# Two transformer blocks on one core: seam work reordered on VectorE and ScalarE, and last tiles with the low products first

### What is the reference?

```python
# block 1
h = rmsnorm(x, pre_mix_g); proj = h @ w_in            # q, k, v of two attentions, forget gate
o_a = swa_sink_attention(...)                         # window of 128, ALiBi, sinks
o_b = forgetting_attention(q_b, k_b, v_b, log_f)      # logit += cumsum(log f)[t] - cumsum(log f)[s]
x = x + rmsnorm(concat(rmsnorm(o_a), rmsnorm(o_b)) @ w_out, post_mix_g)
u = causal_dwconv(rmsnorm(x, pre_ffn_g) @ w_up, conv_w, conv_b)   # D_FF 5632, gate and value
x = x + rmsnorm((gelu(gate) * val) @ w_down, post_ffn_g)
# block 2
proj = rms_norm(x, g_mix) @ w_in_2                    # dilated groups, block-sparse attention, two gates
mixed = sigmoid(g_a) * (ya @ w_branch_a) + sigmoid(g_b) * (yb @ w_branch_b)
x = x + mixed @ w_out_2
x = x + square(relu(rms_norm(x, g_mlp) @ w_up_2)) @ w_down_2      # width 8192
```

### Which lines change?

In the first attention stage the copy of the log gates (L2) and the cumulated row (L3) are placed one half-step earlier on VectorE, the first decay row (R1) directly behind the last read-out of round 0, and later rows at the end of their round. At the start of out1 one weight unit's split is issued in halves among the carried steps, and V moves half a step. Up1_0 spreads its convolutions over three rounds instead of two, and its splits of round 1 follow the read-outs; the norm's sums, spread and mean move with them. The unit ahead of up1_0 and in2 is split in parts around the norm. One more tile of the mixed activations is filled early in mix2, and the splits at the start of out2 are moved. The last tile of out1, of the last dn1, of out2 and of the last dn2 runs its low products into another bank (MB) first and the high ones into its own bank after.

```diff
-            if isinstance(it, int) and it == 0 and (st.name, p) == ("out2", 0):
+            if isinstance(it, int) and (st.name, it) in (("out2", 0), ("up1_0", 1)):
                 return "after"
...
+        APART = ("out1", f"dn1_{len(CHUNKS1) - 1}", "out2", f"dn2_{F2T // KT - 1}")
+
+        def apart(st, p, last):
+
+            return last and p == st.nm - 1 and st.name in APART
...
-            "in1": [("R1", 0, 1), ("S1", 0, 1), ("T0", 0, 1), ("E1", 0, 1), ("V", 1, 1), ("D1", 1, 1), ("O0", 1, 1),
+            "in1": [("L3", 2, 2), ("S1", 0, 1), ("T0", 0, 1), ("E1", 0, 1), ("V", 1, 1), ("D1", 1, 1), ("O0", 1, 1),
                     ("R0", 1, 0), ("S0", 2, 0), ("T1", 2, 1), ("E0", 2, 0), ("D0", 3, 0),
-                    ("O1", 3, 1)],
+                    ("O1", 3, 1), ("R1", 3, 3)],
...
-            "in1": ("in1", {1: ("P1",), 1.5: ("P2",), 2.5: ("P3",)}),
-            "out1": ("in1", {0: ("R1", "S1", "T0", "E1", "V"), 0.5: ("O0", "D1"), 1: ("sums1", "T1"), 1.5: ("spread1", "O1"),
+            "in1": ("in1", {1: ("P1", "L2"), 1.5: ("P2",), 2.5: ("P3",)}),
+            "out1": ("in1", {0: ("K0", "S1", "T0", "J0", "E1"), 0.5: ("O0", "V", "D1", "K1"), 1: ("sums1", "T1"), 1.5: ("spread1", "O1"),
...
-        UP_FIRST = ((),
-                    ("X0@0", "X1@0", "X2@0", "X3@0", "F0@0"),
-                    ("F1@0", "F2@0", "G0@0", "M1@0", "X0@1"),
-                    ("F3@0", "G2@0", "M3@0", "X1@1", "F0@1", "X2@1", "F1@1", "G0@1"))
+        UP_FIRST = (
+            ((), (), (), ()),
+            ((), ("X0@0", "X1@0", "X2@0", "X3@0", "F0@0"), ("F1@0", "F2@0", "G0@0", "M1@0"),
+             ("X0@1", "X1@1", "F3@0", "F0@1", "G2@0")),
+            (("X2@1", "M3@0", "F1@1", "G0@1"), ("X3@1", "M1@1", "F2@1"),
+             ("X0@2", "F3@1", "F0@2", "G2@1"), ("X1@2", "X2@2", "M3@1", "F1@2", "G0@2")))
...
-                for it in range(2):
+                for it in range(3):
                     for p in range(st.nm):
-                        for name in UP_FIRST[p] if it else ():
+                        for name in UP_FIRST[it][p]:
                             step(name[:2], int(name[3]))
                         mtile(st, it, p, False)
-                lo = 2
+                lo = 3
...
-        EARLY_TILES = {2: range(0, 10), 3: range(10, 14)}
-        LAST_TILES = range(14, KT)
+        EARLY_TILES = {2: range(0, 10), 3: range(10, 15)}
+        LAST_TILES = range(15, KT)
...
-                    if st.name == "up1_0" and isinstance(it, int) and it == 1 and (p, kk) in ((0, 4), (1, 1)):
-                        (norm_sums if p == 0 else norm_spread)(NORM_IN[st.name])
+                    if st.name == "up1_0" and isinstance(it, int) and it == 1 and (p, kk) in ((0, 6), (0, 13)):
+                        (norm_sums if kk == 6 else norm_spread)(NORM_IN[st.name])
...
+            def last_tile(st, it, p):
...
+                for kk in range(n):
+                    k, within, slot = at(kk)
...
+                    act = X[:, first_block + kk, :]
+                    h_w, l_w = (w[:, slot, within * P:(within + 1) * P] for w in (whi, wlo))
+                    one = mm(low, h_w, act[:, T:], kk == 0, False)
+                    end = mm(low, l_w, act[:, 0:T], False, kk == n - 1)
...
+                end.then_inc(low_mm, 1)
+                for kk in range(n):
+                    k, within, slot = at(kk)
+                    end = mm(high, whi[:, slot, within * P:(within + 1) * P], X[:, first_block + kk, 0:T],
+                             kk == 0, kk == n - 1)
+                end.then_inc(mt_done, 1)
...
+                if apart(st, p, last):
+
+                    act.wait_ge(low_mm, APART.index(st.name) + 1)
+                    act.wait_ge(ev_done, g - 1)
+                    act.activation(tmp[:, st.bank(p), :], MB[:, 0:T], ACT.Copy).then_inc(tmp_done, 1)
...
                 read_out(st, it, p)
+                if st.name == "in1" and p == 3 and isinstance(it, int) and it == 0:
+                    step("R1", 0)
                 if st.name == "up1_0" and first and p == 1:
                     fold(dve, NORM_IN[st.name], 3, 5)
-                if st.name == "up1_0" and first and p == 3:
                     norm(NORM_IN[st.name])
                 if when == "after":
-                    if (st.name, p) == ("out1", 1):
-                        splits(st, it, 0, last)
+                    if (st.name, p) == ("out2", 0):
+                        splits(ST["mix2"], KT - 1, 3, True)
...
+            def read_apart(st, it, p):
...
+                dve.tensor_tensor(og[:, p % 2, :], tile_of(dest, m), low, ALU.add).then_inc(done, 1)
+
+                dve.wait_ge(mt_done, g + 1)
+                dve.wait_ge(done, count)
+                dve.tensor_tensor(tile_of(dest, m), og[:, p % 2, :], high, ALU.add).then_inc(ev_done, 1)
...
-                elif name == "P2":
+                elif name in ("J0", "K1"):
+                    split(ST["out1"], 0, AHEAD, (int(name[1]),))
+                elif name == "L2":
                     dve.wait_ge(lf_mm, 1)
                     dve.tensor_copy(og[:, 0, :], SB[4][:, 0:T]).then_inc(lf_copy, 1)
-                elif name == "P3":
+                elif name == "L3":
                     dve.wait_ge(c_mm, 1)
                     dve.tensor_scalar(b_fox, SB[4][:, 0:T], cst("mB"), cst("cB"), ALU.mult, ALU.add).then_inc(c_done, 1)
...
                 for n in NORM_BEFORE.get(st.name, ()):
+                    split(st, 0, AHEAD, (0,))
                     norm(n)
-                    split(st, 0, AHEAD)
+                    if st.name == "in2":
+                        split(st, 0, AHEAD, (1, 2))
...
                     fill_mixed(LAST_TILES)
                     splits(ST["mix2"], KT - 1, 2, True)
-                    splits(ST["mix2"], KT - 1, 3, True)
```

More of the change, by code:

```diff
@@ L377, in build @@
         stored = sem("stored")
+        low_mm, low_step = sem("low_products"), sem("low_scaled")
         NORM_BEFORE = {"up1_0": (3,), "in2": (5,)}
@@ L552, in body @@
                     for name, pos, wrap in steps:
-                        if pos == p and (wrap == 0 or (wrap == 1 and not first) or (wrap == 2 and first)):
+                        if pos == p and (wrap == 0 or (wrap == 1 and not first) or (wrap == 2 and first)
+                                           or (wrap == 3 and not first)):
                             step(name, it - 1 if wrap == 1 else it)
@@ L579, in build @@
         block = ctx.enter_context(nc.Block())
+        last1, last2 = f"dn1_{len(CHUNKS1) - 1}", f"dn2_{F2T // KT - 1}"
         @block.sync
@@ L666, in _ @@
             for m in range(KT):
-                sp.wait_ge(x_done, m + 1)
+                if m < KT - 1:
+                    sp.wait_ge(x_done, m + 1)
+                else:
+                    sp.wait_ge(ev_done, ST[last2].g(3, 3) + 1)
                 sp.dma_start(out_d[:, m, :], x[:, m, :]).then_inc(stored, 16)
             sp.wait_ge(stored, 16 * KT)
-        EARLY_TILES = {2: range(0, 10), 3: range(10, 14)}
-        LAST_TILES = range(14, KT)
+        EARLY_TILES = {2: range(0, 10), 3: range(10, 15)}
+        LAST_TILES = range(15, KT)
         A_BASE = {"in1": 0}
@@ L685, in build @@
             n_a += KT
-        last1, last2 = f"dn1_{len(CHUNKS1) - 1}", f"dn2_{F2T // KT - 1}"
         NORMS = [("x", D), (0, N_SWA * HD1), (1, N_FOX * HD1), (0, D), ("x", D), (0, D), ("x", D), (0, D)]
@@ L738, in mtile @@
                     return
+                if apart(st, p, last):
+                    last_tile(st, it, p)
+                    return
                 carried(0, st, it, p, step)
@@ L819, in blocks, with at @@
                         one.then_inc(unit_used, 1)
+            def last_tile(st, it, p):
+                g = st.g(it, p)
+                X = input_of(st, p)
+                first_block = 8 if st.name == "out1" else 0
+                n = st.mtiles[p]
+                low = MB[:, 0:T]
+                high = accumulator(st, it, p)[:, 0:T]
+                pe.wait_ge(ev_done, g - 1)
+                def at(kk):
+                    k, within = divmod(st.start[p] + kk, st.blocks)
+                    return k, within, (st.ubase + k) % W_SLOTS
+                for kk in range(n):
+                    k, within, slot = at(kk)
+                    if within in (0, st.half):
+                        pe.wait_ge(lo_done, st.piece(it, k, 0 if within == 0 else 1) + 1)
+                    act = X[:, first_block + kk, :]
+                    h_w, l_w = (w[:, slot, within * P:(within + 1) * P] for w in (whi, wlo))
+                    one = mm(low, h_w, act[:, T:], kk == 0, False)
+                    end = mm(low, l_w, act[:, 0:T], False, kk == n - 1)
+                    if within == 0:
+                        one.then_inc(unit_used, 1)
+                end.then_inc(low_mm, 1)
[4 more added lines that the diff above has]
+                end.then_inc(mt_done, 1)
             in2_turned = [0]
@@ L871, in norm_sums @@
                 pe.wait_ge(*ACC_DONE[n])
```

(77 more changed lines are left out.)

### What did one profiled run look like?

How to read it: one execution, slowest core, us unless ns; L and a number is a source line. 1 busy time by engine, 2 the same in 40 slices (tenths; PEclk the granted TensorE clock), 3 DMA queues, 4 the chain that set the end, 5 groups by cost and what they waited for, 6 DMA issues and landing times.

```text
span 2593.5 us, 44219 instructions
## 1 busy us (share of the span) xinstructions
PE 2548.4 (98%) x14592; PEld 2239.3 (86%) x14592; DVE 1782.7 (69%) x2957; ACT 1287.3 (50%) x2372; POOL 249.1 (10%) x298
## 2 busy tenths in 40 slices
PE   7999999999999999999999999999999999999999
PEld 6788787888888888889999988888888888888888
DVE  7777788875886788776555556667576665665664
ACT  6566554444444444556556565546454444444442
POOL 0000113310330133100000000000100000000000
PEclk9999999999999999999999999999999999999999
DMA  6444444555555555546555545556455555555553
GB/s 232 157 154 156 162 146 163 190 182 194 181 181 191 189 184 184 189 135 198 176 177 168 179 134 189 189 185 209 164 198 191 180 191 183 188 184 191 181 190 134
DMA packets 163926, 463.59 MB, mean 179 GB/s; under 512 B 18107, under 2 KB 37471, under 8 KB 163807
## 3 DMA queue, kind: packets, MB, share of 16 engines
q1 hardware_dynamic: 163134, 459.91, 53.8%
q0 software_dynamic: 672, 2.11, 0.3%
HBM read 459.81 MB, written 2.14 MB: 178 GB/s over the span
## 4 chain that ended last, share of the span: by engine, by line
PE 81%; DVE 9%; ACT 4%; issue 3%; DMA 2%; POOL 0%; SPq 0%; DVEq 0%; ACTq 0%; POOLq 0%
PE G L697 72%; PE SB L697 8%; DVE wlo L1346 3%; ACT y L1146 1%; ACT whi L1074 1%; DVE wlo L1339 1%; DVE y L1524 1%; PE MB L697 1%; DMA raw<-in_out 0%; DMA raw<-in_in 0%; PE SB L1004 0%; DMA x<-in_xT 0%; ACT y L1153 0%; ACT whi L1065 0%; DVE og L1605 0%
## 5 line engine op out<-in xcount | busy, mean ns | idle before, releaser
L697 PE MATMUL G<-hS,whi 128*128 128x512 f32 x3712 | 1310.3, 400 | 21.9 <-DVE wlo L1346 12.6
L697 PE MATMUL G<-hS,wlo 128*128 128x256 f32 x3712 | 1006.2, 281 | 0.0
L1346 DVE TENSOR_TENSOR wlo<-raw,whi 128x1024 fp32r<-128x1024 f32 (+3 forms) x790 | 900.3, 1180 | 103.2 <-ACT whi L1074 88.5
L697 PEld LDWEIGHTS G<-hS,whi 128*128 128x128 f32 x3712 | 688.5, 189 | 177.1 <-DVE wlo L1346 14.3
L1074 ACT ACTIVATE whi<-raw 128x1024 fp32r<-128x1024 f32 (+3 forms) x790 | 752.4, 998 | 75.5 <-DMA raw<-in_mix 30.0
L697 PEld LDWEIGHTS G<-hS,wlo 128*128 128x128 f32 x3712 | 703.4, 189 | 20.7 <-DVE hS L1754 0.3
L697 PE MATMUL G<-aS,whi 128*128 128x512 f32 x1952 | 682.7, 399 | 1.9 <-DVE og L1418 1.7
L1129 ACT ACTIVATE tmp<-G 128x256 f32<-128x256 f32 x374 | 142.9, 382 | 897.1 <-PE G L697 897.0
L697 PE MATMUL G<-aS,wlo 128*128 128x256 f32 x1952 | 525.3, 281 | 0.0
L697 PEld LDWEIGHTS G<-aS,whi 128*128 128x128 f32 x1952 | 358.3, 188 | 80.7 <-DVE og L1418 2.7
L697 PEld LDWEIGHTS G<-aS,wlo 128*128 128x128 f32 x1952 | 368.5, 189 | 13.5 <-DVE aS L1609 0.3
(11 more groups left out here) (170 smaller groups left out, 1847.7 us busy)
## 6 DMA issues: line engine op xcount, KB each, us to landing
raw<-in_up SPq DMA_DIRECT2D x304, 512.0 KB, 4.6
raw<-in_dn SPq DMA_DIRECT2D x160, 512.0 KB, 4.6
raw<-in_in SPq DMA_DIRECT2D x192, 256.0 KB, 3.4
raw<-in_in SPq DMA_DIRECT2D x64, 512.0 KB, 4.4
raw<-in_out SPq DMA_DIRECT2D x64, 512.0 KB, 4.8
raw<-in_dn SPq DMA_DIRECT2D x64, 448.0 KB, 4.0
raw<-in_mix SPq DMA_DIRECT2D x64, 384.0 KB, 3.1
raw<-in_mix SPq DMA_DIRECT2D x64, 320.0 KB, 3.3
```

Of the source, the lines that this page charges most:

```text
L697: return pe.matmul(o, w, m, start=start, stop=stop, skip_group_check=False)
L1346: dve.tensor_tensor(wlo[:, slot, a * P:b * P], raw[:, h0 % RAW_SLOTS, 0:(b - a) * P], whi[:, slot, a * P:b * P].bitcast(F32), ALU.subtract ...
```

### What were the times without the change?

| | value |
|---|---|
| median of three runs | 2593.4 us |
| the profiled execution's own time | 2595.32 us |
| its span | 2593.5 us |
| TensorE busy | 2548.4 us (98%) |
| VectorE busy | 1782.7 us (69%) |
| ScalarE busy | 1287.3 us (50%) |
| GpSimd busy | 249.1 us (10%) |
| granted TensorE clock, mean | 0.998 |
| TensorE on the chain that ended last | 81% |

### What did the forecast say?

The prediction took TensorE, busy 98% of the span, to bound the kernel; its terms 5 + 2 + 6 + 1.5 + 2 made 16.5 us, about 15 if some returned as new waits, so 2578 us, range 2569 to 2588.

### Did it help?

Faster: a run takes 0.65% less time than it did.

The changed kernel takes 2577.88 us (median of four runs, 2576.25 to 2580.23), against 2594.1 us of the kernel before beside it. The ratio is 0.9935, with a 95% interval of 0.9923 to 0.9946: 16.9 us less, give or take 3 us.

What follows compares the result with a forecast made beforehand.

Steps and rivals of the forecast that it cites:

- The first attention round: First attention round: log gates' copy and cumulated row ahead of the splits, decay row fetched earlier; about 5 of 5.8 us back.
- The later rounds: Attention rounds after the first: the prediction named no gain for them.
- the start of out1: Start of out1, where the weighted-value step and the splits move: about 2 us back.
- The first up stage: up1_0: three rounds, with splits behind the read-outs, recover most of some 8.7 us lost: about 6 us.
- The read-outs at the seam into out2: Read-outs such as those of the seam into out2 hold 3.2 us of waits: about 1.5 us back.
- The four last tiles: Four last tiles take their low products first: about 3 us, say 2 after the extra weight loads.
- as much at three norms: Part of the last tiles' term: the 0.8 us saved at the kernel's end is saved at three norms too.

### Why the prediction held in its total while three of its terms missed

The prediction was 2578 us; the kernel takes 2577.88 us, a ratio of 0.9935 (0.9923 to 0.9946), 16.9 us less. The main cause: work on VectorE and ScalarE was put in another order, so that what TensorE waits for no longer stands behind weight splits, or behind additions that could come later. With the first up stage (up1_0) alone put back the kernel took 2582.69 us (0.9956 of before), 4.8 us more than the changed one; with the attention stage alone put back (the copy of the log gates, the cumulated row and the additions of the decay row) 2585.87 us (0.9964), 8.0 us more. The edits at the seam into out2 and the splitting of units in parts ahead of a norm were not put back alone.

The first attention round. The prediction gave it 5 us, because the copy of the log gates and the cumulated row move ahead of the splits and the decay row is fetched earlier. It gave 5.4 us. With only these two steps put back the kernel took 2582.62 us and the round 6.1 us more: the row was ready at 59.95 us and not at 53.65, and VectorE stood idle 5.6 us for its transfer. The step was right. Its size holds a part that the prediction did not count: behind the wait of 4.25 us for the copy of the turned weights the kernel before ran at a low clock (window, granted clock 0.66), worth 0.34 x 5 = 1.7 us, most of it inside this round.

```profile
...
72.00:77.00 5.00, 4.04 (x17) 3.01 (x18) 3.23 (x5) 4.98 (x15) 0.00 (x0) 0.66 0.15 48
...
```

Against it stands a new wait of 1.25 us in this round of the changed kernel, for another output of VectorE.

The later rounds. The prediction gave them nothing and the start of out1 2 us. Together they gave 4.3 us: about 2.9 in the six later rounds (read-outs 3.60 us earlier at their start and 6.48 at their end) and 1.4 at the start of out1. This term was mis-sized. The prediction took the decay row for a matter of its first transfer. But its four additions, 1.2 us of VectorE, stood at the start of every later round, ahead of the copy of the turned weights. Put back there, at the start of out1 and in the first round, they made this stretch 5.3 us longer: 3.8 in the six rounds, some of it perhaps a low clock at their start, and 1.5 at the start of out1. With the additions left in their new place and only the log gates' copy and the cumulated row put back it was 0.4 us longer. No wait of TensorE in these rounds had shown it: the list of waits held only those of the first round. At the start of out1 the prediction named the wrong step: with the weighted-value step and the splits in their new places and only the additions put back, that part took 51.4 us, as before the change (51.3), against 49.9.

The first up stage. The prediction gave 6 of an estimated 8.7 us lost; it gave 8.1. The term was mis-sized because it held back for a VectorE that is nearly full, and once the same work was spread out, TensorE waited no more than 0.5 us at a time for it. The prediction also saw only part of the mechanism. It named the rounds and the order of splits and read-outs, and did not name the norm. In the kernel before, ScalarE copied the norm's spread at 411.80 us behind two splits that waited for their transfers, and GpSimd waited 8.0 us for it. That made most of the first of the two waits of TensorE for read-outs: with the whole stage put back this wait was 2.15 us, with the norm alone left in its earlier place 0.75. With the norm alone put back the stage took 2.0 us more, with rounds and order alone 4.9 us, of which 1.7 us was a lower clock; with all of it 5.5 us, at full clock. The remaining 2.6 us of the 8.1 are put down to the clock: behind the two waits the kernel before ran two windows of 5 us at 0.73 and 0.68, worth 3.0 us.

In the trace of the kernel before, ScalarE's splits at 408.77 and 410.84 us each followed an idle time for a transfer, and the copy came right behind them at 411.80 us, though TensorE had made the spread at 405 us. The Trainium skill, "TensorE: Matmul & The Clock Gate", under the architectural detail of its Part 1, says that ScalarE and VectorE take their instructions strictly first in, first out; the trace agrees.

The read-outs at the seam into out2. The prediction counted 3.2 us of waits for read-outs, 1.7 of which stood at the start of out1, and expected 1.5 us back. The one wait of this kind at the seam, in the kernel before, is gone in the changed one:

```profile
...
1790.19 0.50 PE L697 MATMUL G<-hS,whi 128*128 128x512 f32 x1 [1.51 <-DVE og L1418]
...
```

Yet from the last tile of mix2 to the last plain tile of out2 the two traces take as long, 93.12 and 93.04 us. The difference is the clock: it was full there in the kernel before and fell to 0.71 over 5 us in the changed one. Of the seven profiles with the changed code at this place, four had no fall, and they took 91.62 to 91.95 us; the three with one took 93.01 to 93.20. So the term was right at full clock, about 1.5 us, and lost to a low clock in the changed kernel's own profile. That the fall comes in some executions only was in no term of the prediction.

The four last tiles. The prediction gave 2 us: 0.8 at the end and as much at three norms, less the extra weight loads. With these tiles computed as all others the kernel took 2577.57 us, no more than with them. The traces show 0.65 us at the end, 0.4 us behind out1, and nothing behind dn1 and out2. The step that failed is "as much at three norms". Behind out2 TensorE went on to the next stage's products without a wait, with these tiles apart or not, so an earlier read-out could give nothing; behind dn1 its waits, 0.5 to 0.6 us for the norm's factor and 1.3 us for the low halves of the activations, were the same both ways, and why was not settled.

That the total came so near is in part luck. The later rounds and out1 gave 2.3 us more than forecast and the up stage 2.1 more; the seam into out2 gave 1.4 less in this profile, and the last tiles 1.0 less. The stretches sum to 19.7 us, more than the 16.5 us of the prediction's sum and the 15 it then went by; the measured ratio makes it 16.9 us. Some of the 19.7 is the clock's: the low windows named above cost the kernel before some 4.7 us (1.7 + 3.0) and the changed one 1.5, and such falls differ from run to run.

### What carries over to other kernels?

Before adding buffers for a wait, look at what stands ahead of the awaited instruction on its own engine: a small copy behind two splits that waited for transfers came 6 to 7 us after its input was ready here (411.80 against 405 us), and GpSimd, the convolutions and TensorE waited for it in turn. Work in the loop's critical order can cost in every round even where the list of waits shows nothing (here some 0.5 us a round for four additions); compare the starts of the same tile in two traces to find it. A wait that vanishes is worth what the stretch loses in length, so measure the stretch between two fixed points and not the sum of waits, and compare the granted clock of both before calling the result the edit's.

### What did the runs show of the hardware?

The clock behind a short wait is not the same from run to run. At the start of out2 the changed kernel and the one with the up stage put back, whose code there is the same, had the same two waits. The timelines of TensorE, first the changed kernel:

```profile
...
1758.38 0.39 PE L712 MATMUL G<-hS,wlo 128*128 128x256 f32 x1 [0.94 <-DVE hS L1863]
1760.22 0.76 PE L712 MATMUL G<-hS,whi 128*128 128x512 f32 x1 [1.23 <-DVE wlo L1421]
...
```

Then the kernel with the up stage put back:

```profile
...
1764.94 0.38 PE L711 MATMUL G<-hS,wlo 128*128 128x256 f32 x1 [0.94 <-DVE hS L1863]
1766.83 0.47 PE L711 MATMUL G<-hS,whi 128*128 128x512 f32 x1 [1.27 <-DVE wlo L1420]
...
```

The windows around these waits (granted clock third from the right), in the same order:

```profile
...
1758.00:1763.00 5.00, 3.39 (x11) 2.72 (x12) 4.40 (x7) 3.93 (x5) 0.00 (x0) 0.71 0.30 97
...
```

```profile
...
1764.00:1769.00 5.00, 2.79 (x16) 2.25 (x16) 3.90 (x7) 4.52 (x6) 0.00 (x0) 1.00 0.18 51
...
```

With waits alike to 0.04 us, one run fell to the lower level for part of the window (a mean of 0.71 between the levels of 1.2 and 2.4 GHz) and the other stayed at the full one; from the last tile of mix2 to the last plain tile of out2 they took 93.04 and 91.62 us. All profiles at this place, with TensorE's waits and the granted clock of 5 us around the second of them:

| what the kernel has | waits, us | granted clock | mix2 to out2, us |
|---|---|---|---|
| before | 0.39, 1.22, then 1.51 | 1.00 | 93.12 |
| the change | 0.94, 1.23 | 0.71 | 93.04 |
| the change, up stage put back | 0.94, 1.27 | 1.00 | 91.62 |
| the change, norm of that stage put back | 0.94, 1.23 | 1.00 | 91.68 |
| the change, rounds and order of that stage put back | 0.94, 1.26 | 1.00 | 91.62 |
| the change, attention stage put back | 0.94, 1.23 | 0.73 | 93.01 |
| the change, log gates and cumulated row put back | 0.95, 1.23 | 0.69 | 93.20 |
| the change, last tiles as all others | 1.31, 1.23 | 1.00 | 91.95 |

In the up stage a wait of 3.12 us left the clock at 1.00 in one kernel and one of 3.24 us was followed by 0.66 in another. Behind the one wait of the first attention round, 4.25 to 4.79 us, it fell in all three kernels that had it. So waits of 2 to 3 us together cost themselves in some runs and some 1.5 us more in others, and a difference of that size between single profiles need not be the effect of an edit. The Trainium skill, "TensorE: Matmul & The Clock Gate", Part 1, says that TensorE's clock is set by how busy the engine has been of late, and that the point at which it rises varies from run to run; the rows agree with the first, and here it was the fall that varied.
